# Other places for four weight splits and one score unit in the attention part of a three-mixer layer stack

### Which function is being tuned?

```python
q, kc, vc, ks, vs, kw, vw, gates, z = jnp.split(h @ w_in, splits, axis=-1)
...
s_s = jnp.einsum('bqgrd,bgqnkd->bgrqnk', qb, k_sel)
s_s = s_s - slopes * d_s
p_s = _masked_softmax(s_s, m_s)
o_s = jnp.einsum('bgrqm,bgqmd->bqgrd', p_s, v_sel)
...
s_w = jnp.einsum('bqgrd,bkgd->bgrqk', qb, kwb)
s_w = s_w - slopes * d_w
p_w = _masked_softmax(s_w, m_w)
o_w = jnp.einsum('bgrqk,bkgd->bqgrd', p_w, vwb)
...
o = gates0 * o_c + gates1 * o_s + gates2 * o_w
o = (o * jax.nn.silu(z))
return o @ w_out
```

### What does the change do?

Three places move; no instruction is added or removed. On TensorE the scores of unit 1 come one value slot later and those of unit 2 come behind the last value slot. On ScalarE the exponentials of unit 2 come behind the two value evictions. On GpSimd the splits of the output projection's first four half slots, which stood behind units 5, 9, 13 and 17, all stand behind unit 3; the splits of the next three, which stood ahead of the last branch split, come behind it.

```diff
             val_slot(3)
             scores(0)
             val_slot(4)
+            val_slot(5)
             scores(1)
-            val_slot(5)
-            scores(2)
             val_slot(6)
             val_slot(7)
+            scores(2)
             for g in range(PAIRS // 2 - 1):
                 turn(2 * g)
@@
             exps(0)
             exps(1)
-            exps(2)
             evict_val(0)
             evict_val(1)
+            exps(2)
             for g in range(PAIRS // 2):
@@
             for n in range(PAIRS):
                 weigh(n)
-                if n % 4 == 1 and 5 <= n < 5 + 4 * RING:
-                    split_weights(2 * SLOT0["nout"] + n // 4 - 1, 2 * SLOT0["nout"] + n // 4)
+                if n == LAG:
+                    split_weights(2 * SLOT0["nout"], 2 * SLOT0["nout"] + RING)
                 if n % 4 == 3 and n // 4 + 2 < KT:
                     slopes(n // 4 + 2)
                 if n % 4 == 2 and n >= 6:
                     split_branches(n // 4 - 1)
-            split_weights(2 * SLOT0["nout"] + RING, 2 * SLOT0["nout"] + RING + 3)
             split_branches(KT - 1)
-            split_weights(2 * SLOT0["nout"] + RING + 3, 2 * NSLOT)
+            split_weights(2 * SLOT0["nout"] + RING, 2 * NSLOT)
```

### What does the profiler show before the change?

How to read it: one execution, slowest core, us unless ns; L and a number is a source line. 1 busy time by engine, 2 the same in 40 slices (tenths; PEclk the granted TensorE clock), 3 DMA queues, 4 the chain that set the end, 5 groups by cost and what they waited for, 6 DMA issues and landing times.

```text
span 1267.5 us, 20779 instructions
## 1 busy us (share of the span) xinstructions
PE 1224.0 (97%) x7578; PEld 973.2 (77%) x7578; DVE 727.1 (57%) x1075; ACT 404.7 (32%) x836; POOL 877.2 (69%) x868
## 2 busy tenths in 40 slices
PE   7999999999999999999999999999999998999996
PEld 5778898778887788878878788765567786778884
DVE  5967674679599411188638337266764469922223
ACT  4176745353301033310320012467762202231112
POOL 7757530877799866798867727579876774567772
PEclk9999999999999999999999999999999999999998
DMA  5322100353325433343668312200006469523331
GB/s 210 99 67 77 57 4 1 94 145 92 99 84 181 159 125 93 98 141 117 183 229 259 97 37 75 67 10 18 9 2 226 142 143 300 181 76 99 99 93 73
DMA packets 86721, 138.18 MB, mean 109 GB/s; under 512 B 16403, under 2 KB 34416, under 8 KB 85616
## 3 DMA queue, kind: packets, MB, share of 16 engines
q1 hardware_dynamic: 48384, 88.10, 22.6%
q10 hardware_dynamic: 38256, 48.97, 12.3%
HBM read 119.19 MB, written 20.91 MB: 111 GB/s over the span
## 4 chain that ended last, share of the span: by engine, by line
PE 71%; POOL 14%; DVE 7%; ACT 3%; issue 2%; DMA 1%; ACTq 1%; DVEq 0%; POOLq 0%
PE ps L418 19%; PE ps L420 19%; PE ps L419 19%; POOL wl L1572 5%; POOL bigB L1636 4%; POOL wh L1570 4%; PE ps L598 2%; PE ps L803 1%; PE ps L909 1%; PE ps L877 1%; PE ps L588 1%; DVE bigB L1726 1%; PE ps L897 1%; DVE bigA L1752 1%; DMA hT<-x 1%
## 5 line engine op out<-in xcount | busy, mean ns | idle before, releaser
L1572 POOL TENSOR_TENSOR wl<-raw,wh 128x512 fp32r<-128x512 f32 x336 | 494.6, 1472 | 26.9
L1570 POOL CAST wh<-raw 128x512 fp32r<-128x512 f32 x336 | 259.8, 773 | 286.0 <-PE ps L420 244.6
L418 PE MATMUL ps<-uH,wh 128*128 128x512 f32 x664 | 263.1, 396 | 1.6 <-DVE uL L1675 1.3
L420 PE MATMUL ps<-uH,wl 128*128 128x512 f32 x664 | 259.2, 390 | 0.0
L419 PE MATMUL ps<-uL,wh 128*128 128x512 f32 x664 | 259.0, 390 | 0.0
L418 PEld LDWEIGHTS ps<-uH,wh 128*128 128x128 f32 x664 | 125.1, 188 | 30.0 <-issue 2.2
L419 PEld LDWEIGHTS ps<-uL,wh 128*128 128x128 f32 x664 | 125.2, 188 | 26.8 <-issue 1.4
L420 PEld LDWEIGHTS ps<-uH,wl 128*128 128x128 f32 x664 | 124.9, 188 | 26.3
L418 PE MATMUL ps<-ffH,wh 128*128 128x512 f32 x256 | 101.1, 395 | 5.3 <-POOL wl L1572 5.3
L419 PE MATMUL ps<-ffL,wh 128*128 128x512 f32 x256 | 99.8, 390 | 0.0
L420 PE MATMUL ps<-ffH,wl 128*128 128x512 f32 x256 | 99.7, 389 | 0.0
(11 more groups left out here) (396 smaller groups left out, 2230.0 us busy)
## 6 DMA issues: line engine op xcount, KB each, us to landing
raw<-wstream SPq DMA_DIRECT2D x336, 256.0 KB, 2.6
b_powers_scratch<-bigB ACTq DMA_DIRECT2D x4, 1024.0 KB, 4.7
c_powers_scratch<-bigB ACTq DMA_DIRECT2D x8, 512.0 KB, 4.2
lags_scratch<-lag_rows_scratch ACTq DMA_DIRECT2D x8, 512.0 KB, 8.9
bigB<-b_powers_scratch ACTq DMA_DIRECT2D x4, 1024.0 KB, 8.9
bigB<-lags_scratch ACTq DMA_DIRECT2D x4, 1024.0 KB, 6.9
bigB<-c_powers_scratch ACTq DMA_DIRECT2D x4, 1024.0 KB, 9.6
hT<-x ACTq DMA_DIRECT2D x4, 512.0 KB, 7.4
```

What stands on the lines that cost most here:

```text
L418: pe.matmul(out, lh, rh, start=first, stop=False)
L420: return pe.matmul(out, ll, rh, start=False, stop=last)
L1570: pool.tensor_copy(wh[:, j, :], raw[:, j, :]).then_inc(half_lead, 1)
L1572: pool.tensor_tensor(wl[:, j, :], raw[:, j, :], wh[:, j, :].bitcast(f32), ALU.subtract).then_inc(half_split, 1)
```

### What were the times without the change?

| what | value |
| --- | --- |
| median of 3 executions | 1269.25 us (1268.21 to 1271.0) |
| the profiled execution | 1269.25 us, span 1267.5 us |
| busy over the span | TensorE 97%, GpSimd 69%, VectorE 57%, ScalarE 32% |
| mean granted clock | 0.994 |
| 832 to 848 us: busy | TensorE 15.76, GpSimd 12.19, VectorE 10.61, ScalarE 12.23 us |
| 881 to 897 us: busy | TensorE 15.07, GpSimd 14.46, VectorE 11.05, ScalarE 11.30 us |
| 930 to 947 us: busy | TensorE 16.70, GpSimd 12.18, VectorE 12.08, ScalarE 13.84 us |
| one split of a half slot, start of the cast to start of the next work | 845.74 to 847.70 us |
| weighing of one unit on GpSimd | 2.37 us |
| one pair of slope tables on GpSimd | 1.36 us |

### What happened to the run time?

The edit cost 0.88% of the run time.

The changed kernel is slower. Beside the kernel before (median 1270.12 us of 4 executions) its median is 1278.85 us of 4; over all executions compared, 29 of the changed kernel among them, it takes 1.0088 times the time before (95% interval 1.0074 to 1.0102), which on 1269.25 us is 11.2 us more, or 1280.4 us. One more execution of the changed kernel, in a slow state, took 1765.36 us at a mean granted clock of 0.652 and is in none of these figures. The profiled execution took 1279.07 us with a span of 1277.2 us, 9.7 us over the span before.

A forecast was written before the change was run, and what follows sets the result against it. GpSimd was taken to bound the attention loop at first, TensorE from about unit 20. Loop 7.9 + 1.4 - 4.6 = +4.7 us, plus 2.7 at slot 4, about +7: 1276.0 us, range 1271.5 to 1280.0.

The forecast's parts named there:

- the burst: Attention loop, GpSimd: four splits behind unit 3, ahead of unit 4's weighting, add 7.9 us against some 1.4 us idle.
- The later scores: Attention loop: VectorE reads unit 2's scores before emptying two value banks, so unit 3's scores come about 1.4 us later.
- the three mechanisms: Four splits together behind unit 3 (7.9 us), unit 2's scores later (1.4 us), output projection's slot 4 split late (2.7 us).
- The wait ahead of slot 4 of the output projection: End of the loop: slot 4's split ready at 965.7, after the last branch piece, TensorE wants it at 962.99: +2.7 us.
- a cost of the restart: Attention loop: the broken lead of three units costs something on restart, added to the loop's sum without a number.
- the give-back: Attention loop: without splits TensorE holds GpSimd's turns at 15.3 us per four units, so four turns return at most 4.6 us.
- no later stage gives anything back: Behind the loop and output projection: no later stage has slack to hide the sum of about +7 us.
- The likeliest case: Whole kernel: about +7 us, giving 1276.0 us; slower by over 0.2% with chance 0.83.

The follow-up runs named there:

- the tail alone: Only the splits of the output projection's slots 4 to 6 moved behind the last branch split, against the kernel before; 1272.28 us, 1.0016 times.
- the burst alone: Only the four early splits of the output projection moved together behind unit 3, against the kernel before; 1274.85 us, 1.0041 times.

### Why was the prediction right in direction and too small?

**The main cause.** Four splits of weights (7.7 us of GpSimd) stand in a row right behind unit 3, where the next work in TensorE's order is the transposes that need unit 4's weighing. TensorE stands still for 6.66 us, restarts at half clock, and gets back only a part. With this move alone the kernel took 1.0041 times the time before (1.0029 to 1.0052), and the loop ended 6.6 us later; with the other two moves in place but the burst behind unit 0, the loop ended only 0.24 us later than before and the kernel took 1.0029 times (1.0017 to 1.0042), where all three moves together take 1.0088 times (1.0074 to 1.0102). The splits of the output projection's slots 4 to 6 behind the last branch are second: alone 1.0016 times (1.0006 to 1.0025), 4.65 us behind at the start of the state-space part. The later scores are third: 1.1 us in the trace, 1.0002 times (0.9992 to 1.0012) in time.

**What held.** Slower was forecast with a chance of 0.83, and the three mechanisms named are the three that the traces show. The later scores were put at 1.4 us and cost 1.1. The burst, put at 7.9 us (four splits of 1.97 us, of which the four in a row took 1.92 each), cost 7.5 of pure waiting: behind unit 4's transposes and their value product TensorE went on at 855.56 us instead of 845.40, 10.16 us later, of which 1.1 is the scores' and 1.5 the clock's. The wait ahead of slot 4 of the output projection was put at 2.7 us, and is 2.67: slot 3's last matmul starts at 969.99, so slot 4 was due 0.23 us behind it, at 970.22, and starts at 972.89 us.

**What failed: the price of the waits was their length alone.** The prediction named a cost of the restart but gave it no number, and nothing in its sum stood for the lower granted clock behind a wait. After the 6.66 us the clock was 0.50, the level of 1.2 GHz, and two groups of matmuls took 1.97 and 3.00 us instead of 1.09 and 2.38, 1.5 us more. After the 2.67 us at slot 4 (2.50 us idle by the timeline's row) the slot took 4.43 us instead of 2.72, 1.7 us more, and there useless matmuls put into the wait kept the clock at 1.00 and gave 1.4 us back by the next stage, beside the same 330 GB/s of DMA traffic. Together 3.2 us were missing in the sum. The Trainium skill states, in "TensorE: Matmul & The Clock Gate", section "What's actually happening", that the throttled state is the default, and that activity releases it. This case's trace agrees: 0.50 behind the wait of 6.66 us, and 1.00 again from 855.6 us, with TensorE at work.

**What failed: the give-back.** After the burst the turns of four units run without splits, and the prediction let TensorE hold them at 15.3 us against 16.45 before, so that 4.6 us would come back. They ran at 15.64 us (value products at 860.75 and 876.38), one of the four at 15.98 (884.52 to 900.50), and 3.0 us came back, from 10.16 to 7.2 us. The 15.3 was taken as 30.63/2 from a stretch that reached into the end of the loop, 908.92 to 939.55 us. TensorE's rows inside it, in the kernel before:

```profile
916.42 2.38 PE L909 MATMUL ps<-bigB,bigA 128*64 128x512 f32 x16
...
923.54 1.09 PE L897 MATMUL ps<-const_table,bigB 128*128 128x128 f32 x8 [0.43 <-POOL bigB L1636]
924.56 2.37 PE L909 MATMUL ps<-bigB,bigA 128*64 128x512 f32 x16
...
932.06 2.37 PE L909 MATMUL ps<-bigB,bigA 128*64 128x512 f32 x16
```

Of its four pairs only the second has the longer form of 8.14 us, with a wait for GpSimd's weighing in it, which in the changed kernel's turns stands once in each (7.50 + 8.14 = 15.64).

**What failed: no later stage gives anything back.** In the profiled execution of the changed kernel TensorE was 11.6 us late when the state-space part took in its first inputs, and 1.9 us of it came back by the end. The chains of waits show where, at the third of its four groups of input matmuls (the chunk inputs), before and after:

```profile
1054.87 5.49 DMA bigA<-u_scratch
...
1060.40 3.43 PE ps L985 x64
```

```profile
1066.47 5.01 DMA bigA<-u_scratch
...
1071.52 2.08 PE ps L985 x64
```

The third chunk inputs ran mostly at half clock before (granted clock 0.56 from 1060.4 to 1063.8 us) and at full clock after (1.00 from 1071.5 to 1073.6 us): 1.35 us, and the way there took 0.5 us less. That stage is not steady, and each kernel has one trace of it. It gave back 0.9 us with the tail alone, and took 0.7 us with the burst alone and 2.1 us with useless matmuls in both waits. So this return is in part luck, and why the clock is low there in some traces stays open.

**The sum.** 1.1 (scores) + 7.5 (burst) + 1.5 (clock) - 3.0 (give-back) + 2.7 (slot 4's wait) + 1.7 (its clock) - 1.9 (later) = 9.6 us, where the spans differ by 9.7. All these terms are read from the same two traces, so their sum accounts for the span and does not test it; what tests the causes are the kernels with single moves. The prediction's terms were 1.4 + 7.9 - 4.6 + 2.7 = 7.4, written as about 7, hence 1276.0 us. The measured ratio gives 1280.4 us, just over the upper bound of 1280.0; the profiled execution and the median of four executions, 1279.07 and 1278.85 us, lie just under it. The likeliest case left out a cost and overrated a return, and the upper bound had no room for both.

**What stays open.** The clock's share of the burst, 1.5 us, is read from the rows and was not taken away by any run; at slot 4 it was. The three single moves add up to 0.59% in time, and all together cost 0.88%. The intervals are about 0.1% wide on each side and the stage with the chunk inputs moves the delay by up to 2 us in either direction, which may be the rest; no run tells whether the waits also make each other worse. In the traces the parts add up to 12.4 us where the whole is 11.6, so they show no such surplus.

### What carries over to other kernels?

Work that an engine has to do anyhow should be put where that engine was idle and the engine behind it still has something queued; read the idle times before each place, not the engine's busy share, and follow the next engine's program in order to see what it can still do. A wait put into TensorE costs its length and the slower stretch behind it, here 1.5 us on 6.66 and 1.7 us on 2.67, so price both from rows at the lower clock. When a pace is read for a loop, take it over whole turns of the loop and not over its last one, since the end leaves out work that every other turn has.

### What did the runs show of the hardware that was not expected?

- A TensorE wait of only 2.50 us, by the timeline's row, at slot 4 of the output projection was enough for the granted clock to go to 0.50 shortly after, though TensorE was again busy without a gap: matmuls of 128x512 started 0.43 us apart instead of 0.23. With the wait shortened to 0.79 us by useless matmuls it stayed at 1.00. With the four splits behind unit 0 a wait of 1.92 us left it at 1.00 (832.7 to 845 us), and the one of 2.50 us at slot 4 in the same trace was followed by 0.50 (965 to 968 us).
- Useless matmuls in a wait are no sure means. With 5.42 us of them ahead of two waits of 1.32 and 1.06 us, the granted clock was still 0.67 and 0.66 over the eight transposes and the value product behind, which took 1.53 and 3.57 us where they took 1.97 and 3.00 without the filling and 1.09 and 2.38 in the kernel before.
- The mean granted clock was 0.9895 over 29 executions of the changed kernel and 0.9938 over 21 of the kernel before. In the kernel with useless matmuls in both waits it was 0.993 and the time was no better; in its one trace the third chunk inputs came late.
